# Two gate/up tiles abreast at the start of an FFN, with four smaller edits of order and engine, in a fused decoder layer

## What was changed

Five edits. (1) `side` starts an FFN: for A0 in f1 A it issues the gate and the up matmuls of hidden tile 0 chunk by chunk, in two banks; in f2 A and f2 B it does so for hidden tiles 0 and 1 together, in four banks, for each of the two prompt blocks. `gate` and `up_proj` issue nothing on PE for those tiles. (2) For the norms F1A0 (the first) and ZB1 (the last) each matmul of the sum waits for its own square. (3) The FFN strand yields a due time (the landing of its slab, or the last hidden tile) before many of its pieces. (4) The copies of the prompt attention's values go from VectorE to ScalarE. (5) The sample attention's strand stands ahead of those of B0 and B1.

```diff
+ONE_BY_ONE = ("F1A0", "ZB1")
+TOGETHER = {("f1", "A"): ((0,), ("A0",)), ("f2", "A"): ((0, 1), ("A0", "A1")), ("f2", "B"): ((0, 1), ("B0", "B1"))}
+def abreast(F, t, fl, b):
+    fls, bs = TOGETHER.get(F, ((), ()))
+    return t == 0 and fl in fls and b in bs
...
+    def side(self, F, fls, b, ws, slots, nid, first):
...
+        for k in range(8):
+            if k % 2 == 0:
+                e.wait_ge(*self.ev("h", nid, k // 2))
+            for fl in fls:
+                m = ws[fl][2][:, :].rearrange("p (s k c) -> p s k c", s=2, k=8)
+                for j in range(2):
+                    ins = e.matmul(ps[fl, j][:, 0:W], m[:, j, k, :], C.hF[:, k, f0:f0 + W], start=(k == 0), stop=(k == 7))
+                    if k == 7:
+                        ins.then_inc(*self.filled(slots[fl][j], ("gfull", "gu")[j], F, 0, fl, b))
...
+        if nid in ONE_BY_ONE:
+            for c in range(8):
+                e.wait_ge(*self.ev("sq", nid, c))
+                ins = e.matmul(ps[:, 0:W], C.onesm[:], sb[:, c, :], start=(c == 0), stop=(c == 7))
+            ins.then_inc(*self.filled(slot, "sum", nid))
+            return
         e.wait_ge(*self.ev("sq", nid, 6))
         e.wait_ge(*self.ev("sq", nid, 7))
...
-            e.tensor_copy(C.yM8[:, 2 * h + dc, :], C.psb[slots[dc][0]][:, :]).then_inc(*self.taken(slots[dc], "o", b, h, dc))
+            e.copy(C.yM8[:, 2 * h + dc, :], C.psb[slots[dc][0]][:, :]).then_inc(*self.taken(slots[dc], "o", b, h, dc))
...
-            head = 5 if grp_head(F, t) else 0
-            front = blocks[:2] if F == ("f2", "B") else blocks[:1]
+            fls, bs = TOGETHER.get(F, ((), ())) if t == 0 else ((), ())
+            head = 5 if grp_head(F, t) else len(fls)
+            front = blocks[:1] if F == ("f1", "A") else blocks[:2]
...
-            for fl in range(head):
+            for fl in fls:
                 ws.append(slab(C.W[fid + "gu"][f0 + fl]))
+            for b in bs:
+                side(b, ws)
+                for fl in fls:
+                    for s in hidden(t, fl, b, ws[fl], b == blocks[0]):
+                        yield s
+                    yield 0.0
...
+            for fl in range(len(fls), head):
+                ws.append(slab(C.W[fid + "gu"][f0 + fl]))
+                yield land(ws[fl])
...
                 w = ws[fl] if fl < head else slab(C.W[fid + "gu"][f0 + fl])
+                if F != ("f1", "A") or t < 2:
+                    yield land(w)
...
                     w = slab(C.W[fid + "d"][4 * t + dp], 2 * nf * 128)
+                    yield max(land(w), K.when(("a", F, t, nf - 1, blocks[0])))
...
+                if F != ("f1", "A"):
+                    yield max(land(ws[0]), K.when(("a", F, t, nf - 1, order[0])))
...
-                    K.give(vs[h][0], K.dve(0.69, end))
-                    K.t["o", h] = K.give(vs[h][1], K.dve(0.69))
+                    K.give(vs[h][0], K.act(0.61, end))
+                    K.t["o", h] = K.give(vs[h][1], K.act(0.61))
...
-    live = [[0.0, i, g] for i, g in enumerate((early(), blocks_a(), mixer_s(), blocks_a1(), stats_b(), blocks_b0(), blocks_b1(), sample(), ffns))]
+    live = [[0.0, i, g] for i, g in enumerate((early(), blocks_a(), mixer_s(), blocks_a1(), stats_b(), sample(), blocks_b0(), blocks_b1(), ffns))]
```

More of the change, by code:

```diff
@@ L308, in load_x, with side @@
     def load_x(self, b): pass
+    def side(self, F, fls, b, ws, slots, nid, first): pass
     def gate(self, F, t, fl, b, w, slot, ti, nid, first): pass
@@ L384, in group @@
         return ins
+    def side(self, F, fls, b, ws, slots, nid, first):
+        C, e, W, f0 = self.C, self.e, BLK[b][1], FCOL[b]
+        ps = {}
+        for fl in fls:
+            if first:
+                self.slab(ws[fl])
+            for j in range(2):
+                ps[fl, j] = self.room(slots[fl][j])
+        for k in range(8):
[3 more added lines that the diff above has]
+                m = ws[fl][2][:, :].rearrange("p (s k c) -> p s k c", s=2, k=8)
+                for j in range(2):
+                    ins = e.matmul(ps[fl, j][:, 0:W], m[:, j, k, :], C.hF[:, k, f0:f0 + W], start=(k == 0), stop=(k == 7))
+                    if k == 7:
+                        ins.then_inc(*self.filled(slots[fl][j], ("gfull", "gu")[j], F, 0, fl, b))
     def gate(self, F, t, fl, b, w, slot, ti, nid, first):
         C, e, W, f0 = self.C, self.e, BLK[b][1], FCOL[b]
+        if abreast(F, t, fl, b):
+            return
         if first:
@@ L416, in norm_sum @@
             return
+        ps = self.room(slot)
+        sb = sq[:, 0:4 * W].bitcast(BF16).rearrange("p (c t) -> p c t", c=8)
+        if nid in ONE_BY_ONE:
[3 more added lines that the diff above has]
+            ins.then_inc(*self.filled(slot, "sum", nid))
+            return
         e.wait_ge(*self.ev("sq", nid, 6))
         e.wait_ge(*self.ev("sq", nid, 7))
-        ps = self.room(slot)
-        sb = sq[:, 0:4 * W].bitcast(BF16).rearrange("p (c t) -> p c t", c=8)
         self.group(ps[:, 0:W], [(C.onesm[:], sb[:, c, :]) for c in range(8)]).then_inc(*self.filled(slot, "sum", nid))
@@ L826, in soft_exp, with values @@
                 ins.then_inc(*self.taken(slots[i // 2], "ex", ai, i // 2))
+    def values(self, ai, p, b, h, slots, yfr):
+        C, e = self.C, self.e
+        for f in yfr:
+            e.wait_ge(*self.ev(*f))
+        for dc in range(2):
+            e.wait_ge(*self.full(slots[dc]))
+            e.copy(C.yM8[:, 2 * h + dc, :], C.psb[slots[dc][0]][:, :]).then_inc(*self.taken(slots[dc], "o", b, h, dc))
     def turn(self, ai, k, p, slot, free):
@@ L1286, in ffn, with side @@
         F = (fid, grp)
+        pre = {}
+        def side(b, ws):
+            fls = TOGETHER[F][0]
+            for fl in fls:
+                pre[fl, b] = (K.take(), K.take())
+            E.side(F, fls, b, ws, {fl: pre[fl, b] for fl in fls}, nid_of(fid, b), b == blocks[0])
+            for part in range(4):
+                K.pe(4 * len(fls) * BLK[b][1], K.when(("h", nid_of(fid, b), part)))
         def hidden(t, fl, b, w, first):
             W = BLK[b][1]
-            g, t_ = K.take(), tt.take()
+            alone = not abreast(F, t, fl, b)
+            g, u = (K.take(), None) if alone else pre[fl, b]
+            t_ = tt.take()
             ti = (t_, tt_user.get(t_))
@@ L1297, in hidden @@
             E.gate(F, t, fl, b, w, g, ti, nid_of(fid, b), first)
-            end = K.pe(8 * W, max(ready, 0.0))
+            end = K.pe(8 * W, max(ready, 0.0)) if alone else K.P
             end = K.dve(0.154 + W / 960.0, K.act(0.17 + W * 0.00083, max(end, free), "tanh"))
             K.give(g, end)
-            if b != "S":
+            if alone and b != "S":
                 yield 0.0
-            u = K.take()
+            if alone:
+                u = K.take()
             E.up_proj(F, t, fl, b, w, u, g, ti)
-            end = K.dve(0.154 + W / 960.0, max(K.pe(8 * W), end))
+            end = K.dve(0.154 + W / 960.0, max(K.pe(8 * W) if alone else K.P, end))
             K.t["a", F, t, fl, b] = K.give(u, end)
@@ L1315, in ffn @@
         for t, (f0, nf) in enumerate(THIRDS):
-            head = 5 if grp_head(F, t) else 0
-            front = blocks[:2] if F == ("f2", "B") else blocks[:1]
+            fls, bs = TOGETHER.get(F, ((), ())) if t == 0 else ((), ())
+            head = 5 if grp_head(F, t) else len(fls)
+            front = blocks[:1] if F == ("f1", "A") else blocks[:2]
             back = [b for b in blocks if b not in front]
             ws = []
-            for fl in range(head):
+            for fl in fls:
                 ws.append(slab(C.W[fid + "gu"][f0 + fl]))
+            for b in bs:
+                side(b, ws)
+                for fl in fls:
+                    for s in hidden(t, fl, b, ws[fl], b == blocks[0]):
+                        yield s
+                    yield 0.0
+            if fls and F == ("f1", "A"):
+                done.add(("head", 0))
+                yield 0.0
+            for fl in range(len(fls), head):
+                ws.append(slab(C.W[fid + "gu"][f0 + fl]))
+                yield land(ws[fl])
                 for b in front:
```

## What the kernel has to compute

```python
def layer_forward(x, conv_buf, lru_h, pool_buf, mem_k, mem_v, pos0, p):
    x = x + 0.5 * swiglu(rmsnorm(x, p['ffn1_norm']), p['ffn1_w_gate'], p['ffn1_w_up'], p['ffn1_w_down'])
    h = rmsnorm(x, p['mix_norm'])
    proj = h @ p['w_in']
    ...
    x = x + jnp.concatenate([y_lru, y_pool], axis=-1) @ p['w_out']
    x = x + cross_attend(rmsnorm(x, p['xattn_norm']), mem_k, mem_v, p['xattn_wq'], p['xattn_wo'])
    x = x + 0.5 * swiglu(rmsnorm(x, p['ffn2_norm']), p['ffn2_w_gate'], p['ffn2_w_up'], p['ffn2_w_down'])
    return x, conv_buf, lru_h, pool_buf
```

## Where the time went without the edit

| | before |
|---|---|
| time, median of 3 runs | 1436.04 us (1435.83 to 1437.07) |
| profiled execution: its time / its span | 1437.07 us / 1435.5 us |
| spans of the 8 cores | 1428.5 to 1435.5 us |
| busy on the slowest core: PE / DVE / ACT / POOL | 1366.7 / 844.7 / 507.5 / 143.5 us |
| share of PE in the chain that ended last | 88% |
| longest waits of PE: first squares (DVE) / `hF` (DVE) / slabs `f1d` (DMA) | 17.0 / 9.1 / 6.4 us |

### Profiler output for the unedited kernel

The page is one execution under the profiler, slowest core; times in us unless marked ns, Lnnn a source line. Parts: engine busy times, 40 slices in busy tenths (PEclk is TensorE's granted clock), DMA queues, the critical chain, the costliest instruction groups (busy, mean ns, idle before and its releaser), DMA issues.

```text
span 1435.5 us, 23245 instructions; the slowest of 8 cores (1428.5 to 1435.5 us)
## 1 busy us (share of the span) xinstructions
PE 1366.7 (95%) x7553; PEld 681.7 (47%) x7696; DVE 844.7 (59%) x1580; ACT 507.5 (35%) x957; POOL 143.5 (10%) x303
## 2 busy tenths in 40 slices
PE   4999999999999998999989999999999999999996
PEld 1456555544445454445434445444454455555552
DVE  3654444478765756754667764666646754444445
ACT  2321321135723334534453724236335342010123
POOL 1001000000011011011001110110111011000000
PEclk9999999999999999999999999999999999999998
DMA  9689633336486589776456776596867588334303
GB/s 229 108 187 182 117 67 68 69 57 108 84 145 102 84 130 162 131 133 105 85 98 115 123 131 103 103 148 109 139 114 127 90 199 151 67 60 74 67 2 132
DMA packets 44613, 161.57 MB, mean 113 GB/s; under 512 B 5328, under 2 KB 7376, under 8 KB 43216
## 3 DMA queue, kind: packets, MB, share of 16 engines
q0 software_dynamic: 38448, 137.77, 58.0%
q1 hardware_dynamic: 6048, 22.30, 4.6%
HBM read 286.14 MB, written 11.67 MB: 207 GB/s over the span
## 4 chain that ended last, share of the span: by engine, by line
PE 88%; DVE 4%; DMA 4%; issue 2%; ACT 2%; DVEq 0%; SPq 0%; ACTq 0%; POOL 0%; POOLq 0%
PE psb L383 81%; PE psb L517 4%; DMA ring<-f1d 2%; DVE hF L920 2%; PE psb L593 1%; PE psb L557 1%; DMA xT<-x 1%; DVE xT L920 1%; PE psb L571 1%; DMA ring<-f2gu 0%; DVE nmx L1119 0%; ACT R L823 0%; ACT RS L823 0%; ACT sgt L637 0%; DVE R L994 0%
## 5 line engine op out<-in xcount | busy, mean ns | idle before, releaser
L383 PE MATMUL psb<-hF,ring 128*128 128x512 bf16 (+1 forms) x3447 | 663.1, 348 | 17.4 <-DVE hF L920 9.1
L383 PEld LDWEIGHTS psb<-hF,ring 128*128 128x128 bf16 x3520 | 312.6, 98 | 348.8 <-issue 31.7
L383 PE MATMUL psb<-a,ring 128*128 128x512 bf16 (+1 forms) x1722 | 333.0, 348 | 14.1 <-DMA ring<-f1d 6.4
L637 ACT ACTIVATE sgt<-psb 128x512 f32<-128x512 f32 (+1 forms) x220 | 117.0, 533 | 441.3 <-PE psb L383 413.1
L383 PEld LDWEIGHTS psb<-a,ring 128*128 128x128 bf16 x1760 | 157.0, 98 | 176.3 <-issue 19.3
L874 DVE SCALAR_TENSOR_TENSOR sgt<-sgt,psb 128x512 f32<-128x512 f32 (+1 forms) x220 | 133.1, 605 | 165.9 <-ACT sgt L637 164.8
L890 DVE SCALAR_TENSOR_TENSOR xT<-psb,xT 128x512 f32<-128x512 f32 (+1 forms) x240 | 137.5, 605 | 85.6 <-PE psb L383 82.9
L882 DVE TENSOR_TENSOR a<-sgt,psb 128x512 bf16<-128x512 f32 (+1 forms) x220 | 133.4, 606 | 52.2 <-PE psb L383 33.6
L383 PE MATMUL psb<-hM,ring 128*128 128x512 bf16 x625 | 146.4, 379 | 1.3 <-DMA ring<-win 0.5
L383 PEld LDWEIGHTS psb<-hM,ring 128*128 128x128 bf16 x640 | 62.6, 98 | 73.6 <-issue 1.8
L655 ACT ACTIVATE hM<-xT 128x512 f32<-128x512 f32 x80 | 48.8, 632 | 91.2 <-DVE xT L1111 53.8
(11 more groups left out here) (176 smaller groups left out, 1043.8 us busy)
## 6 DMA issues: line engine op xcount, KB each, us to landing
ring<-f1gu POOLq DMA_DIRECT2D x44, 512.0 KB, 8.2
ring<-f2gu POOLq DMA_DIRECT2D x44, 512.0 KB, 6.2
ring<-win POOLq DMA_DIRECT2D x30, 512.0 KB, 7.2
ring<-wout POOLq DMA_DIRECT2D x20, 512.0 KB, 6.4
ring<-wq POOLq DMA_DIRECT2D x20, 512.0 KB, 7.6
ring<-wo POOLq DMA_DIRECT2D x20, 512.0 KB, 6.8
ring<-ck POOLq DMA_DIRECT2D x16, 512.0 KB, 6.7
ring<-cv POOLq DMA_DIRECT2D x16, 512.0 KB, 5.9
```

The costliest lines, as they stand in the source:

```text
L383: ins = self.e.matmul(out, l, r, start=(i == 0), stop=(i == len(pairs) - 1))
L637: e.activation(C.sgt[t_][:, 0:W], C.psb[slot[0]][:, 0:W], AF.Tanh, scale=0.5).then_inc(*self.up("tanh", "t", F, t, fl, b))
```

## Timing with the edit

The edit saved 0.91% of the run time.

The kernel after takes 1423.3 us (median of 4 runs, 1422.3 to 1424.3), the kernel before 1436.55 us beside it: ratio 0.9909, 95% interval 0.9893 to 0.9925, so 13 us faster. The slowest core's span went from 1435.5 to 1421.4 us.

What follows compares the result with a forecast made beforehand. TensorE was taken as the bound, 1366.7 of 1435.5 us busy. Savings at the start, the end and f2 A came to about -12 us, with 2 us lost in the middle: 1426 us, range 1417 to 1437.

Steps and rivals of the forecast that it cites:

- 2.6 us by sums as the squares come: Program start, first norm sum: about two of eight matmuls left after its last square, 2.6 us saved.
- 2.7 us by gate and up abreast: After the last part of the first normalized input: four matmuls left, six less at 0.45 us, 2.7 us saved.
- at the end 1.6 us: Last norm sum, eight matmuls in 1.89 us: one left behind the last square, 1.6 us saved.
- At the start of f2 A about 5 us: Start of f2 A: eight matmuls per input part mostly remove TensorE's waits, clock probably holds, 5 us saved.
- F2 B gains nothing: Start of f2 B: it hardly waits for its input, so no gain there.
- The reshuffled middle: Due times and earlier sample attention reshuffle the middle: 2 us lost, perhaps off by 6 either way.
- The strongest way to be slower: Sample and mixer slabs together make two more stretches like 530 us: some 18 us, about 1442 us; slower 0.12.

## Review

### Why the prediction was right in the time and wrong in most of its terms

The main cause of the gain is the order in which the strands' work and slabs are sent, not the tiles abreast at the start of the second FFNs: those cost 6 us, and the two ends of the program brought 3.7. For the place of the sample attention this is shown, as that edit moves nothing but the order; for the due times and the value copies together it is the likeliest reading (below). Built up in order of the runs: the first FFN's start and the two sums alone took the kernel from 1437.02 to 1433.28 us (ratio 0.9973, 0.9962 to 0.9984); with the sample attention ahead as well, 1427.46 us (0.9932, 0.9919 to 0.9944); with due times and value copies on ScalarE added, 1417.28 us (0.9859, 0.9844 to 0.9874); and with the two tiles abreast in the second FFNs, that is the whole change, 1423.3 us (0.9909, 0.9893 to 0.9925). So about 4, 6 and 10 us were won and 6 given back. That the forecast of 1426 us came near is luck in part. It counted on about 12 us from the tiles abreast and the sums and on a loss of 2 us in the middle. The runs showed 3.7 us from the two ends, a loss of 6 us at the second FFNs and some 16 us of gain from the sample's place, the due times and the value copies.

- *At the start, 2.6 us by sums as the squares come and 2.7 us by gate and up abreast; at the end 1.6 us.* At the end this was right: from the last sum of S to the end of the last sum it takes 29.4 us before and 27.8 after. At the start it was right only as far as the first hidden tile. The first sum ended 3.2 us sooner, and the second tile's first matmul started at 26.85 us in place of 31.50, 4.7 us sooner, near the 5.3 forecast. But then TensorE had no next work: in the profile after it waits 2.27 us for the squares of A1, with these edits alone 1.06 and 2.09 us for weight slabs, and of that kernel's lead 1.8 us are left at the first attention block. So these edits alone gave 3.7 us in place of 6.9. The step that failed is to count each matmul taken from the front as time won at the end; the next inputs were not there that much sooner.

- *At the start of f2 A about 5 us, since with eight matmuls a part the waits go and the clock holds.* Wrong: it lost 1 to 2 us against the same kernel with nothing abreast in the second FFNs. It was true for A0: 32 matmuls in 7.07 us with no gap. But then A1 needs four more PSUM banks. Four are full of A0's tiles, and two are held by the sample's values, which are summed over several slabs; VectorE, which must empty A0's banks, is busy with the 16 chunks of input for A0 and A1 until 721 us. So TensorE waited 4.37 us in one piece, and ran 32 matmuls in 9.76 us where 7.07 is the time at full clock. The step that failed counted TensorE's work for each part of the input and left out who empties the banks. With one tile abreast, in two banks, that wait vanished: the kernel took 1419.47 us, and this stage 2.4 us less than with nothing abreast. So the idea held where the banks were free, and four of them were too many. The Trainium skill, page "PSUM — Partial Sum Buffer", section "Specifications (TRN2)", gives eight banks per partition, each as large as one 512-column output. The trace agrees with that count: ten such outputs were wanted at 719 us, and TensorE waited for the release of A0's first tile.

- *F2 B gains nothing, as it hardly waits for its input.* It lost 3 to 4 us, the larger part of the 6: the same work around its start, counted by matmul columns, took 253.9 us after the change, 253.1 to 253.2 with four banks here and two in f2 A, and 250.0 with nothing abreast in either. The forecast asked only what TensorE waits for before; with four banks asked for by each of two blocks it waits for VectorE to empty them, 1.21 and 1.58 us in the kernel with two banks in f2 A, and no such wait is there with nothing abreast.

- *The reshuffled middle loses 2 us, off by at most 6 either way.* It was the largest term of all, with the other sign. From the norm sum ahead of A0's attention to that ahead of A1's the time fell from 204.9 to 198.3 us, where DMA is full (a share of 1.04 from 530 to 580 us) and TensorE waits for slabs. Without the due times it is 206.1 us, with the value copies on VectorE 204.3: it takes both. Part of it is one slab of the sample's keys, issued ahead of the last down-projection slab before and behind it after: with that slab alone moved the waits there fell from 8.0 to 5.8 us, yet the kernel only from 1433.3 to 1431.5, within the intervals. The rest of it came only with both edits in place, and so did a clock of 1.00 there. The two edits also took 2.5 us out of the work around f2 B's start (252.5 us without them, 250.0 with them, both with nothing abreast in the second FFNs). The other large part is the place of the sample attention: with the two ends alone ahead of it, 5.8 us. The step that failed is the sign of this term: the forecast took a new order for a disturbance, where it filled TensorE's idle time. Whether ScalarE's own work matters, or only that the order is made for other times, no run separates; so for these two edits the cause stays open that far.

- *The strongest way to be slower: sample slabs drawn together make more stretches in which DMA is full and TensorE waits.* They were drawn together: from 760 to 900 us the DMA share rose from 0.73 to 0.96, and to 1.00 with the two ends and the sample's place alone. TensorE's idle time there was 1.2 us before and 0.3 us after in both. So here the full DMA load cost TensorE nothing, as the FFN had tiles to run beside it. The danger lay on the other side: with all the other edits and the sample behind, its last group ran alone and the kernel took 1459.36 us (1.0153, 1.014 to 1.0167).

### What to carry to other kernels

Before work is issued abreast into more accumulators, count all the accumulators that are held at that moment, and ask which engine empties them and what stands ahead of that in its queue: here one tile abreast in two banks won 2.4 us and two tiles in four lost 1 to 2 at the same place. Where an order is made by strands with priorities, try the long thin strand (small matmuls, many slabs) early, so that thick work is left to cover the waits of the others, and the end of the stage doesn't wait for it. A change of several edits should be taken apart even when the sum came out as forecast: here a part of one edit cost 6 us, where the whole gained 13.

### What the runs showed of the hardware that was not expected

At the start of f2 A much the same idle time went with either level of the clock. With five waits of 0.73 us and two matmuls between them, once fourteen, as with nothing abreast in the second FFNs, PE was busy for 17.34 us of the 21 from 712 to 733 us and the granted clock of the slowest core was 1.00. With one wait of 4.37 us, as after the change, it was busy for 16.63 us and the clock was 0.84: the 32 matmuls behind the wait took 9.76 us, those ahead of it 7.07, at the upper level. Nor did one long wait always bring the fall. With the value copies back on VectorE every core waited 3.77 or 3.78 us in one piece at this place; behind that wait A1's 32 matmuls took 7.07 us on three cores and 8.75 us or more on the others. Two cores of that run:

```profile
728.40 7.07 PE L411 MATMUL psb<-hF,ring 128*128 128x512 bf16 x31 [3.78 <-DVE a L921]
...
726.44 9.63 PE L411 MATMUL psb<-hF,ring 128*128 128x512 bf16 x32 [3.77 <-DVE a L921]
```

The kernel before had only short waits too, a first one of 1.34 us and then three of 0.73 or less, and its clock fell; so the length of the longest wait is not all of it, and these rows don't settle what is. The Trainium skill, page "TensorE: Matmul & The Clock Gate", section "What's actually happening", says that the clock has two levels, 1.2 and 2.4 GHz, and depends on how busy TensorE was of late; the slower and the faster matmuls here agree with that, without showing more of the rule.
